# Expert layers of two transformer blocks: from split fp32r weights on tiles of 128 slots to plain f32 on tiles of 32 slots in four column groups

### What does this kernel compute?

```python
def moe_ffn(x, w_router, b_router, w_gate, w_up, w_down):      # xt: 256 x 1024
    s = sigmoid(xt @ w_router)                                  # 16 experts in 4 groups of 4
    biased = s + b_router
    grp = argmax(sum of the 2 best of each group of biased)     # one group per token
    top_e = the 2 best of that group; w = s[top_e] / sum
    gate[token, top_e] = w                                      # zero elsewhere
    h = silu(xt @ w_gate[e]) * (xt @ w_up[e])                   # 1024 -> 256, per expert
    return sum_e (h * gate[:, e]) @ w_down[e]                   # 256 -> 1024
```

### Which lines change?

Expert weights are no longer split. A set is the weights of one expert index in all four groups for two k blocks (gate and up, 16 sets a layer) or for half of the output columns (down, 8 sets), 2 MB, fetched by two DMAs into one of four places which lie over `raw`, `w_hi` and `w_lo`. Slots are rows of tiles of 32: eleven tiles, tiles 0 to 3 the first of each group, 4 to 10 spare ones that take what is over, in order of group. With group 3's first tile once more they fill three quads of four tiles (`TILE_AT`). Each tile takes the weights of its group. Of a quad, tile 0's group is read from a register (`first_group`); others have a fixed group or one of four copies that ScalarE and VectorE make of each set (`copied`) at an address from a register of theirs. Every matmul is plain f32, 32 stationary slots by 512 columns, into 32 partitions of PSUM. All quads take part in all four experts: 24 matmuls a set, 24 sets a layer.

Hidden values are turned per quad between quads of the next set (`behind`), and copied once by ScalarE. Routing gets steps that place tokens in tiles and number the spare tiles' groups. The gather has 384 columns in eight banks. Half of the scatter is done after the first set of the second half of down. SP starts the first set when the last dense unit is split, the second when the last dense unit is used, the rest in order when a place is free; dense units after the experts are fetched when 22 of 24 sets are done.

```diff
+SLOT = 32
+SPARE = T // SLOT - 1
+QUADS = 3
+TILE_AT = [[EG, 0, 1, 2], [EG + 1, 3, EG + 3, EG + 4], [EG + 2, EG + 5, EG + 6, EG + 7]]
+K_SETS = KD // 2
+SETS = EG * (K_SETS + 2)
+PLACES = 4
...
 # SP
+            def experts(at, layer):
+                units_before = at - MOE_UNITS * layer
+                for n in range(SETS):
+                    place = n % PLACES
+                    if n == 0:
+                        sp.wait_ge(lo_done, 2 * (SLOTS + units_before))
+                    elif n == 1:
+                        sp.wait_ge(unit_done, SLOTS + units_before)
+                    elif n >= PLACES:
+                        sp.wait_ge(set_done, layer * SETS + n - PLACES + 1)
+                    for i in range(2):
+                        sp.dma_start(moe_w[:, EG * place + 2 * i:EG * place + 2 * i + 2, :]...,
+                                     stream[at + 2 * n + i]).then_inc(set_in[place], 16)
...
+            sp.wait_ge(set_done, SETS - 2)
...
 # ScalarE (VectorE the same for copies 1 and 3 with tensor_copy)
+                def copied(n):
+                    act.wait_ge(set_in[n % PLACES], seen.more(set_in[n % PLACES], 2 * 16))
+                    if n >= 2:
+                        act.wait_ge(set_done, before + n - 1)
+                    for i in range(2):
+                        act.activation(copies[n % 2][:, 2 * i, :],
+                                       moe_w[:, bass.ds(groups[i] + EG * (n % PLACES), 1), :]...,
+                                       ACT.Copy).then_inc(act_copied, 1)
+                for n in range(1, SETS):
+                    copied(n)
+                    e, behind = divmod(n - 1, K_SETS)
+                    if e < EG and behind == K_SETS - 1:
+                        for i in range(QUADS * e, QUADS * e + QUADS):
+                            silu(i)
+                    if 0 < e <= EG and behind == 0:
+                        for i in range(QUADS * (e - 1), QUADS * e):
+                            hidden_copied(i)
+                    if n == EG * (K_SETS + 1):
                         out_hi(0)
...
 # VectorE, routing
+                step(dve.tensor_tensor(r_place, const("places")..., win..., ALU.mult))
+                dve.tensor_reduce(r_near, r_place[:, 0], AX.X, ALU.add)
+                step(dve.tensor_reduce(r_far[:, :, EG:EG + 1]..., r_place[:, 1], AX.X, ALU.add))
                 tokens_lo(0)
...
+                dve.tensor_tensor(r_more..., in_group..., const("more")..., ALU.is_gt)
                 step(dve.tensor_tensor(r_slot, rank, r_win, ALU.mult))
+                dve.tensor_reduce(r_spare, r_more, AX.X, ALU.add)
                 step(dve.tensor_reduce(r_at, r_slot.rearrange(by_token, a=TT), AX.X, ALU.add))
+                dve.tensor_tensor(r_near, r_near, r_at, ALU.add)
+                step(dve.scalar_tensor_tensor(r_far[:, :, 0:EG], r_spare..., float(SLOT), win, ALU.mult, ALU.mult))
+                step(dve.tensor_reduce(r_offset, r_far, AX.X, ALU.add))
+                step(dve.scalar_tensor_tensor(r_offset, r_at, float(SLOT), r_offset, ALU.is_ge, ALU.mult))
+                step(dve.tensor_tensor(r_at, r_near, r_offset, ALU.add))
...
 # TensorE
+                        first_group = [pe.value_load(run_group[0:1, d:d + 1], min_val=0, max_val=EG - 1)
+                                       for d in range(QUADS)]          # between the gather's halves
...
+                def weights_of(n, q, j, k):
+                    place, c = n % PLACES, slice(512 * k, 512 * k + 512)
+                    v = TILE_AT[q][j]
+                    if j == 0:
+                        return moe_w[:, bass.ds(first_group[q] + EG * place, 1), c]
+                    if v < EG:
+                        return moe_w[:, EG * place + v, c]
+                    if v < EG + SPARE:
+                        return copies[n % 2][:, v - EG - QUADS, c]
+                    return moe_w[:, EG * place + EG - 1, c]
+                def by_runs(n, q, out, x_of, first, last):
+                    if q > 0:
+                        pe.wait_ge(act_copied, seen.more(act_copied))
+                        pe.wait_ge(dve_copied, seen.more(dve_copied))
+                    for k in range(2):
+                        for j in range(4):
+                            ins = pe.matmul(out[SLOT * j:SLOT * j + SLOT, :], x_of(k, j), weights_of(n, q, j, k),
+                                            start=first and k == 0, stop=last and k == 1, skip_group_check=True)
+                    return ins
+                def turn(i):
                     pe.wait_ge(moe_hid, seen.more(moe_hid))
+                    if i >= 2:
+                        pe.wait_ge(moe_hid_copied, copied + i - 1)
...
+                for e in range(EG):
+                    for m in range(K_SETS):
+                        if e > 0 and m == 0:
+                            gate_up(e, m, lambda q: turn(QUADS * (e - 1) + q))
+                        elif m > 0:
+                            gate_up(e, m)
+                for e in range(EG):
+                    down(0, e, (lambda q: turn(QUADS * (EG - 1) + q)) if e == 0 else None)
+                for e in range(EG):
+                    down(1, e)
+                    if e == 0:
+                        pe.wait_ge(moe_out_lo, seen.more(moe_out_lo, QUADS))
+                        ...                                  # residual, then half of the scatter
```

More of the change, by code:

```diff
@@ L644, in fetch @@
                     sp.dma_start(raw[:, s, c], stream[at, :, c]).then_inc(landed, 16)
[L646 to L672, removed]
-                    if u < SLOTS:
-                        for c, landed in zip(UNIT_HALVES, (raw_full[r], raw_rest[r])):
-                            sp.dma_start(raws[r][:, c], stream[source, :, c]).then_inc(landed, 16)
-                    else:
-                        sp.dma_start(raws[r], stream[source]).then_inc(raw_full[r], 16)
-                ring[0] += len(MOE_ORDER)
-                seen.more(lo_done, 2 * len(MOE_ORDER))
@@ L930, in moe @@
+                before = SETS if last else 0
                 act.wait_ge(logits_out, seen.more(logits_out))
@@ L953, in moe @@
+                seen.more(moe_hid, QUADS)
+                if not last:
+                    act.wait_ge(set_done, SETS - 1)
+                    ring[0] += 1
+                    split_hi()
+                    split_hi()
                 out_hi(1)
@@ new lines, in copied @@
+                def copied(n):
+                    dve.wait_ge(set_in[n % PLACES], seen.more(set_in[n % PLACES], 2 * 16))
+                    if n >= 2:
+                        dve.wait_ge(set_done, (SETS if last else 0) + n - 1)
+                    for i in range(2):
+                        dve.tensor_copy(copies[n % 2][:, 2 * i + 1, :],
+                                        moe_w[:, bass.ds(groups[i] + EG * (n % PLACES), 1), :].rearrange(
+                                            "p a c -> p (a c)")).then_inc(dve_copied, 1)
@@ L2182, in gate_up @@
[L2182 to L2191 removed]
+                    ins.then_inc(gathered, 1)
+                sets = [0]
@@ L2226, in scatter @@
                     return ins
-                pe.wait_ge(slots_lo, seen.more(slots_lo, 2))
+                copied = seen.at(moe_hid_copied)
                 gate_up(0, 0)
-                pe.wait_ge(slots_lo, seen.more(slots_lo, 2))
-                gate_up(0, 1)
-                for half in range(2):
-                    pe.matmul(psd[:, 2 + half, 0:16], zero[:, 0:P], zero[:, 0:16], start=True, stop=False,
-                              skip_group_check=True)
+                pe.wait_ge(slots_act, seen.at(slots_act) + K_SETS - 1)
@@ L2276, in diagonal @@
+                seen.more(moe_hid_copied, EG * QUADS)
+                for q in range(QUADS):
+                    pe.wait_ge(moe_out_lo, seen.more(moe_out_lo))
+                    for piece in (2, 3):
+                        ins = scatter(piece, q)
+                        if q == QUADS - 1:
+                            ins.then_inc(z_done, 1)
             def diagonal(out, mask):
```

449 lines of the change are left out of this document (215 added, 234 removed).

### What does the profiler show before the change?

One profiled execution on the slowest core, in us unless ns is written; L12 is line 12 of the kernel. 1 busy time (PEld: TensorE's weight loads), 2 busy tenths in 40 slices (PEclk: granted clock), 3 DMA queues, 4 the chain that ended last, 5 costly groups with the idle time before them and its releaser, 6 DMA issues.

```text
span 1915.3 us, 30776 instructions
## 1 busy us (share of the span) xinstructions
PE 1895.3 (99%) x12030; PEld 1686.0 (88%) x12036; DVE 1449.4 (76%) x1907; ACT 1101.4 (58%) x1455; POOL 49.0 (3%) x61
## 2 busy tenths in 40 slices
PE   9999999999999999999999999999999999999998
PEld 7888999998889888999998888989788898688887
DVE  6875777677767876686777776885799988768997
ACT  6654545565546655454546554644677764756775
POOL 0000000000000000000000000000010001301000
PEclk9999999999999999999999999999999999999999
DMA  8555556356565556555355565543599854037994
GB/s 294 192 191 194 186 192 195 111 174 199 181 200 182 191 192 196 177 191 186 132 181 174 195 198 176 189 149 104 224 375 380 312 174 161 24 128 311 365 380 156
DMA packets 89682, 388.38 MB, mean 203 GB/s; under 512 B 10096, under 2 KB 10096, under 8 KB 74832
## 3 DMA queue, kind: packets, MB, share of 16 engines
q1 hardware_dynamic: 88992, 383.87, 57.7%
q0 software_dynamic: 560, 2.67, 0.3%
HBM read 385.45 MB, written 1.05 MB: 202 GB/s over the span
## 4 chain that ended last, share of the span: by engine, by line
PE 92%; DVE 5%; ACT 1%; DMA 1%; DVEq 1%; issue 1%; SPq 0%; POOL 0%; ACTq 0%
PE psa L1964 38%; PE psd L2070 9%; PE psa L2070 8%; PE psd L1964 7%; PE psd L2075 4%; PE psd L2122 4%; PE psa L2122 4%; PE psa L2075 4%; PE psa L2126 2%; PE psd L2126 2%; DVE w_lo L1173 1%; PE psa L2293 1%; DMA raw<-weights 1%; PE psa L2657 1%; PE psd L2667 1%; PE psd L2688 1%
## 5 line engine op out<-in xcount | busy, mean ns | idle before, releaser
L1173 DVE TENSOR_TENSOR w_lo<-raw,w_hi 128x1024 fp32r<-128x1024 f32 x496 | 588.5, 1229 | 187.6 <-ACT w_hi L777 185.3
L777 ACT ACTIVATE w_hi<-raw 128x1024 fp32r<-128x1024 f32 x250 | 263.3, 1053 | 293.2 <-PE psa L1964 166.8
L1964 PE MATMUL psa<-x_both,w_hi 128*128 128x256 f32 x1984 | 360.8, 284 | 1.1 <-DVE arena L1586 0.6
L1964 PEld LDWEIGHTS psa<-x_both,w_hi 128*128 128x128 f32 x1984 | 309.8, 192 | 2.4 <-DVE arena L1586 0.8
L1964 PE MATMUL psa<-x_both,w_lo 128*128 128x256 f32 x992 | 280.7, 283 | 0.0
L779 ACT ACTIVATE w_hi<-raw 128x1024 fp32r<-128x1024 f32 x250 | 261.3, 1045 | 2.8 <-DMA raw<-weights 2.8
L1964 PE MATMUL psa<-w_hi,slots_x 128*128 128x512 f32 x640 | 201.9, 396 | 0.7 <-DVE w_lo L1168 0.5
L1964 PEld LDWEIGHTS psa<-x_both,w_lo 128*128 128x128 f32 x992 | 190.3, 192 | 0.0
L1168 DVE TENSOR_TENSOR w_lo<-raw,w_hi 128x2048 fp32r<-128x2048 f32 x60 | 138.9, 2315 | 12.3 <-ACT w_hi L772 11.4
L1964 PEld LDWEIGHTS psa<-w_hi,slots_x 128*128 128x128 f32 x640 | 116.6, 188 | 25.6 <-DVE w_lo L1168 2.5
L1964 PE MATMUL psa<-w_lo,slots_x 128*128 128x512 f32 x320 | 125.2, 391 | 0.0
(11 more groups left out here) (416 smaller groups left out, 3402.3 us busy)
## 6 DMA issues: line engine op xcount, KB each, us to landing
raw<-weights SPq DMA_DIRECT2D x500, 512.0 KB, 4.9
raw<-weights SPq DMA_DIRECT2D x60, 1024.0 KB, 7.2
raw_y<-weights SPq DMA_DIRECT2D x36, 1024.0 KB, 7.1
x<-weights SPq DMA_DIRECT2D x18, 1024.0 KB, 7.2
h<-x_in SPq DMA_DIRECT2D x1, 1024.0 KB, 4.9
result<-h SPq DMA_DIRECT2D x2, 512.0 KB, 2.9
sml<-smalls POOLq DMA_DIRECT2D x1, 895.0 KB, 10.3
cst<-consts POOLq DMA_DIRECT2D x1, 683.5 KB, 7.6
```

Of the source, the lines that this page charges most:

```text
L777: act.activation(w_hi[:, s, UNIT_HALVES[0]], raw[:, s, UNIT_HALVES[0]], ACT.Copy).then_inc(hi_done, 1)
L1173: dve.tensor_tensor(w_lo[:, s, c], raw[:, s, c], w_hi[:, s, c], ALU.subtract).then_inc(lo_done, 1)
L1964: ins = pe.matmul(out, lhs, rhs, start=first and n == 0, stop=last and n == 2, skip_group_check=True)
```

### How fast was the old version?

| | |
|---|---|
| runs of the program | 1915.26 us median of 3 (1915.23 to 1915.86) |
| profiled execution | 1917.12 us, span in the trace 1915.3 us, mean granted TensorE clock 0.997 |
| TensorE busy | 1895.3 us, 99% of the span |
| weight loads, VectorE, ScalarE, GpSimd busy | 1686.0, 1449.4, 1101.4, 49.0 us |
| HBM read | 385.45 MB |

### What was predicted before the run?

TensorE was taken to bound the expert stages; the terms summed to a stage of 154.0 us instead of 180.7, 53.4 less over two stages, so 1862 us at the median. The range of 8 in 10 was 1842 to 1908.

### What happened to the run time?

Faster: a run takes 3.0% less time than it did.

The median over the runs beside each other is 1915.56 us before (1915.23 to 1917.27, four runs) and **1858.26 us** after (1853.44 to 1863.12, four runs). The ratio is 0.9701, with a 95% interval of 0.9688 to 0.9714: 3.0% faster, 57 us. The forecast was 1862, 53 us. The profiled execution of after took 1858.72 us (span 1856.9).

The account below looks back on a forecast made before the run.

Parts of the forecast that it names:

- A set: TensorE's 24 plain f32 matmuls per expert weight set, four column groups at once: 5.3 us, between 5.16 and 5.58.
- A turn: Transposes of hidden values between quads on TensorE: 0.22 us plus 0.14 for the break, 0.4 with rounding up, 12 a stage.
- Routing: Added VectorE operations and wider one-hots ahead of the gather, all exposed: 2.35 us a stage, bounds 1.5 to 3.5.
- The stall: In the first set, quad 1 waits for VectorE's first weight copy: 2.8 us, bounds 1.5 to 4.
- The clock: Longer routing could bring a half-clock stretch per layer: 0 to 7 us, in the range, not in the sum.
- Handover: Dense fetches after the experts wait for set 22 of 24: expected free, uncovered could lose 0 to 5 us once.
- the DMA's reserve: In the expert stage, four sets fetched ahead cover 388 GB/s asked against 368 sustained; used up only below 344 GB/s.
- rival 2: In the expert stages DMA binds, at 320 GB/s beside four f32 streams: 8 us a layer and some stalls, 1880 us; chance 0.06.
- rival 3: The register-addressed matmul heading each row of four ends the overlap: 5.2 us more a set, 2110 us; chance 0.09.
- Groups not kept full: In the expert sets the four column groups hold only the burst's ratio: 6.0 us a set, 1896 us; chance 0.17.
- The clock at 1.2 GHz in the experts: TensorE's clock stays halved through the expert sets: 250 us more, 2110 us; chance 0.05.
- A chain of waits: Expert sets wait on something in the chain set, copy, quad: 2 us a set, 1958 us; chance 0.03.

Follow-up runs that it names:

- warm_gap: The changed kernel with 11 matmuls on zeros between quads 0 and 1 of the first set, where TensorE waits: 1853.64 us.
- few_rounds: The changed kernel with quads 1 and 2 computing only the first k block, 8 rounds a set instead of 12: 1814.4 us.
- half_fetch: The changed kernel, fetching only the first of a set's two transfers from the fifth set of each layer on: 1858.16 us.
- fixed_heads: The changed kernel with the first matmul of each row reading a fixed group's weights instead of a register's: 1858.34 us.
- one_group: The changed kernel with all four tiles of a row computed into the first 32 partitions, one column group: 2589.96 us.
- two_groups: The changed kernel with tiles 0 and 2 of a row in column group 0, tiles 1 and 3 in group 1: 2095.55 us.
- control: The changed kernel run once more, unaltered, as the measure for kernels beside it: 1857.62 us.
- pairs_warm: The changed kernel with gates and turned one-hots behind the first set's quad 0, turns 0 and 1 joined, 13 zero matmuls instead of 6 before the gather: 1846.06 us.

### Why was the prediction right?

Its mechanism and its size held; step by step, the stage of layer 0, in us:

- **A set**: 5.15, for 5.3 chosen between 5.16 and 5.58. The lower bound was right to the hundredth: quads follow each other without a gap. 23 x 0.15 = 3.5 a stage in the kernel's favour, the largest error of a term.
- **A turn**: 0.50 for 0.4. The transposes occupy 0.37 and not the 0.22 of the earlier trace rows, and 0.13 falls to the next quad: 12 x 0.1 = 1.2 against.
- **Routing**: the gather starts at 1361.49 where it started at 1359.39. The work ahead already stands 0.35 later in that profile, so it is 1.8, for 2.35 (1.0 in layer 1).
- **Gather**: 5.8 for 6.2.
- **The stall**: 2.4 for 2.8. It is where the prediction had it, on VectorE's copy; the copy takes 0.69 and not 1.2, near the end of the choice that I had not taken, and the loads 1.5 for 1.6.
- **The clock**: left out of the sum, with 0 to 7 in the range. It was 1.7 to 1.8 in each first set, behind the stall and not behind thin matmuls; with the stall filled the clock did not fall there (warm_gap), and in few_rounds it held once although the stall was open. The profile of after has one more such stretch, 6.8 us from 1686.5 on, from the router's matmuls of layer 1 to its zeros and so ahead of the ranking.
- **Gates and turned one-hots** 2.14 for 2.4, residual and half scatter 4.76 for 4.7, tail 3.4 for 3.5.
- **Handover** 0 to 5: nothing. From the end of one stage's scatter to the next ranking of tokens (L2157, in after L2174) before took 182.0 us, after takes 181.5, and either has 10.2 us at a clock of 0.50 in it.

Together, from that ranking (1357.0 before, 1357.4 after) to the end of the scatter: 183.1 before and 154.7 after, 28.4 gained, and 29.6 in layer 1 (183.1 and 153.5), where the forecast had 26.7 each. Of the 4.6 us between 58.0 and 53.4 the terms of layer 0, taken twice, give 4.3: +7.0 from the set's price, -2.4 from the turns, -3.6 from the clock, and +3.3 from routing, gather, stall and gates (0.55 + 0.4 + 0.4 + 0.3 a layer). So the total came closer than its terms: errors of both signs, up to 3.5 us a layer, partly cancelled, and that part is luck.

**The premise that was wrong**, without harm to the sum, is the DMA's reserve. The forecast took 368 GB/s for what the DMA sustains and needed the four sets in hand to come out. The ceiling is 421, so there was never a shortage at 380; rival 2 could only have held if contention lowered that ceiling, and half_fetch and few_rounds show none. A reading was loose as well: against rival 3 stood that register-addressed matmuls to psd keep 2.72 us for twelve, but the row at 1376.65 belongs to the first run, whose outputs have fixed addresses, and in the later runs the register names the output, not the moving weights. Those take as long:

```profile
1411.15 2.72 PE psd L1964 x12
```

What settles rival 3 is fixed_heads. (And 720 x 0.227 is 163.4, not 163.9.)

**The rivals.** Groups not kept full (1896) fell with 5.15 a set, and by one_group and two_groups with the exact halves. Register heads that run alone (2110) fell with fixed_heads. The clock at 1.2 GHz in the experts (2110) fell with 1.00 in both windows. A chain of waits (1958) fell with the same 5.15, with TensorE busy in all of both windows, and with half_fetch, whose pitch does not move when half of the data is missing.

### What carries over to other kernels?

Before you price packed matmuls by a ratio, find whether the bursts in your own trace are fed back to back: the steady rate, not the short burst's total, is the price of a long stream. Plain f32 against split fp32r is a question of how few rows you can pad to, and lost here by 4% of the kernel's time at equal padding. Look for the first hole at the start of a stage, and put work that has to be done anyway into it: it is charged once as idle time and, in nine of ten cases here, again as reduced clock behind it.

### What did the runs show of the hardware?

- Plain f32 matmuls of 32 stationary columns by 512: 0.429 us a record in series, and four in different column groups in the time of one, for 80 us without a break, at a granted clock of 1.00.
- A hole of 2.4 us in TensorE's work was followed, in after and control, by 3.4 us at a granted clock of 0.50 although TensorE was busy all through them; in few_rounds the same hole in layer 0 was not. Zeros or work in the hole, and the first set stays at 1.00. In one_group quad 0 takes 6.87 us and covers the wait for the copy: no hole, and the windows of its first set are at 1.00.
- Where such a stretch falls differs between executions of one kernel: the executions of after lie between 1853.4 us (mean granted clock 0.997) and 1863.1 (0.993), those of pairs_warm within 0.7 (0.998 to 0.999).
- A core's DMA moved 421 GB/s for 80 us while TensorE read f32 weights, and 428 in a short stretch.
- Two register loads for addresses left VectorE idle for 1.49 us and ScalarE for 1.61, so 0.75 and 0.8 us each, about as much as the copy of 128x1024 that one is for (0.69 on VectorE, 1.05 on ScalarE).
